# Routing with fewer TensorE products, low token parts on GpSimd, moved splits, and a third layer whose rows are turned before their root is known

## The chip, the cores and the metric

The kernel runs on one core of a Trainium2 chip. The metric is the device time of one execution in microseconds (us), the median of several runs; lower is better.

## What is computed

Two blocks of two layers each, on 256 tokens of 1024 numbers in float32. The first two layers (L = 0 and 1) mix a convolution, a differential attention and a pooling, and the next two (L = 2 and 3) a gated spatial mixer and a latent attention, both with an attention over a memory of 256 rows. Each layer ends in a hierarchical mixture of experts. The third layer (L = 2) begins with an RMS norm, a matrix product, and the norm of the memory's rows. Cut to what the change touches:

```python
mem_kv = rms_norm_2(mem, mem_norm_g) @ w_mem_kv
h = rms_norm_2(x, norm1_g[i])          # x * rsqrt(mean(x*x) + eps) * g
z = h @ w_in; uv = gelu(z[..., :2 * A_WIDTH]); q_mem = z[..., 2 * A_WIDTH:]
...
g_prob = softmax(t @ w_group + b_group)          # 4 groups
g_idx = argmax(g_prob)
e_logits = t @ w_expert + b_expert               # 4 groups x 4 or 8 experts
e_sel = the logits of the experts of group g_idx
top_w, top_i = top_k(softmax(e_sel), 2)
y = sum over the two of weight * expert(t)
```

## The kernel before

**Products.** A float32 product is made of three products of high and low parts (float32r): `three` (line 647) issues high x high, high x low and low x high. Weights come in units of 1 MB by DMA from SP's queue into a ring of four raw slots; ScalarE writes a unit's high part (line 1453), VectorE its low part (`split`, line 2053, two halves), and there are three places for split units. The low part's end frees the raw slot, and the next DMA of SP waits for that (line 405). A strip of a mixer is two units of 24 matmuls each. An expert is three units of 12 matmuls each.

**Turning.** Activations are transposed on TensorE (`turn`, line 665), ScalarE copies the transposed block out of PSUM as high part, and VectorE subtracts it for the low part. `turn_raw` (lines 1463 and 2070) does the same with a gain per row as scale.

**Head of the third layer.** TensorE takes four units of memory products (keys, then values, lines 1241 and 1242), whose operand XH3, XL3 lies in the same memory as the turned rows TH, TL. VectorE meanwhile finishes the norm of layer 1 (`("ln2", 1)`), measures the rows (`measure`, line 2136), waits for ScalarE's root, and scales the rows by root and gain into Y (`finish_rms`, line 2154). TensorE turns Y (line 1243) and starts the strip of memory queries (line 1245) when all four groups have their low parts. The order on every engine is written out by hand.

**Routing** (`experts(L)` on each engine). For L = 2 and 3 the rows after the mixer (x added on line 2763) are turned in two halves; TensorE takes the routing products over eight chunks (lines 728 and 730), the last four after the low parts of both last groups. ScalarE copies the logits, 72 x 256, out of PSUM. `turn_logits` (lines 738 and 739) turns them and sums the parts of high and low weights, by products with the identity in float32, two instructions each. VectorE (line 2205, then `first_best`) adds the bias and finds the best of four groups (OH4). `ranks` (lines 746 to 750) counts on TensorE how many tokens ahead of each one chose its group, in five float32 products of two instructions. VectorE meanwhile picks the group's scores (lines 2210 to 2218), then makes the key of each token and the selection matrix SP3 in six pieces (line 2234). TensorE gathers the tokens by SP3 (lines 770 and 771) from the high part HH (ScalarE) and the low part HL (VectorE, line 2186); ScalarE and VectorE take the gathered chunks out (lines 1533 and 2318). A split of a unit stands between selection and `two_best`; then come the low parts, `weights` and `table`, another split, and the copy of the gates (line 2385), on which the first activation of the first expert waits. L = 0 and 1 run the same steps between units of another product.

For L = 2 and 3 before, on VectorE:

```python
low_tokens(slice(0, 512), ("hh", L, 0))
rooted(("n2", L), TB)
low_tokens(slice(512, D), ("hh", L, 1))
...
done(("sel", L))
if L >= DEPTH:
    split()
...
else:
    two_best()
```

## Time and profile before

| | us |
|---|---|
| median of 3 runs | 1572.5 (1572.43 to 1573.7) |
| the profiled execution | 1575.8 |
| its span, first to last instruction | 1574.0 |

One core, mean granted TensorE clock 0.98 of full speed. TensorE's matmuls are busy for 1499.9 us of the span, its weight loads for 1228.4, VectorE 1316.9, ScalarE 1041.5, GpSimd 104.8. Matmuls overlap in the records, so the start of one to the start of the next says what it costs. In the timeline, a bracket behind a row gives the idle time of the engine ahead of it and what ended it.

### The profile page before, as it was taken

What the parts mean: (1) busy time and instruction counts of PE and PEld (TensorE: products, weight loads), DVE (VectorE), ACT (ScalarE), POOL (GpSimd) and SP (SyncE); (2) the same over time, 40 slices, a digit from 0 to 9 for tenths busy, and PEclk for the clock granted to TensorE, in tenths of its full rate; (3) what the DMA queues carried; (4) which work ended last, traced back from release to release, by engine and by line L of the source; (5) the groups of instructions that cost most, each with busy time, mean ns of one, the idle gap of its engine ahead of it and who ended that gap; (6) DMA issues with size and microseconds to landing.
All of it is one profiled execution on the core that took longest, in us unless ns stands there. A gap on an engine that the chain in (4) does not pass through costs nothing.

```text
span 1574.0 us, 21212 instructions
## 1 busy us (share of the span) xinstructions
PE 1499.9 (95%) x7150; PEld 1228.4 (78%) x7150; DVE 1316.9 (84%) x1970; ACT 1041.5 (66%) x1523; POOL 104.8 (7%) x204
## 2 busy tenths in 40 slices
PE   8999999979999999989989999999898989999998
PEld 5887877858878778778767888888787778888886
DVE  6778899877878998876678999889886789999897
ACT  4555677745646777648456777777586557787775
POOL 4020000030205000020110000000000000000000
PEclk9999999989999999999989999999999989999999
DMA  9435699974437899853557999999542439999996
GB/s 310 153 116 174 204 340 352 325 228 163 158 121 240 292 347 327 274 193 135 149 161 246 361 357 361 359 338 355 203 138 94 139 101 359 360 359 361 357 333 225
DMA packets 307792, 400.27 MB, mean 254 GB/s; under 512 B 16716, under 2 KB 221260, under 8 KB 307428
## 3 DMA queue, kind: packets, MB, share of 16 engines
q1 hardware_dynamic: 298500, 382.00, 73.1%
q0 software_dynamic: 9184, 16.91, 3.7%
q8 instruction: 58, 0.95, 0.2%
q14 instruction: 50, 0.41, 0.1%
HBM read 397.80 MB, written 1.05 MB: 253 GB/s over the span
## 4 chain that ended last, share of the span: by engine, by line
PE 70%; DVE 20%; ACT 4%; DMA 3%; issue 2%; SPq 0%; DVEq 0%; ACTq 0%; POOLq 0%
PE bank L648 19%; PE bank L649 19%; PE bank L650 19%; DVE w_lo_at L2053 8%; DMA raw_at<-in_moe_w_dram 3%; ACT w_hi_at L1453 1%; PE bank L796 1%; PE bank L665 1%; PE bank L823 1%; PE bank L965 1%; PE bank L770 1%; DVE uc_at L2635 1%; PE bank L771 1%; DVE t_lo_at L2075 1%; ACT probs_a_at L1690 0%
## 5 line engine op out<-in xcount | busy, mean ns | idle before, releaser
L2053 DVE TENSOR_TENSOR w_lo_at<-raw_at,w_hi_at 128x1024 fp32r<-128x1024 f32 (+1 forms) x730 | 853.8, 1213 | 91.4 <-ACT w_hi_at L1453 77.0
L1453 ACT ACTIVATE w_hi_at<-raw_at 128x1024 fp32r<-128x1024 f32 (+1 forms) x730 | 726.2, 1046 | 152.9 <-PE bank L650 69.7
L648 PE MATMUL bank<-w_hi_at,xs_hi_at 128*128 128x512 f32 x800 | 322.7, 403 | 4.0 <-DVE w_lo_at L2053 1.6
L650 PE MATMUL bank<-w_hi_at,xs_lo_at 128*128 128x512 f32 x800 | 313.6, 392 | 0.0
L649 PE MATMUL bank<-w_lo_at,xs_hi_at 128*128 128x512 f32 x800 | 313.5, 392 | 0.0
L648 PE MATMUL bank<-w_hi_at,t_hi_at 128*128 128x512 f32 (+3 forms) x528 | 211.4, 400 | 15.6 <-DVE t_lo_at L2065 7.8
L649 PE MATMUL bank<-w_lo_at,t_hi_at 128*128 128x512 f32 (+3 forms) x528 | 204.1, 387 | 0.0
L650 PE MATMUL bank<-w_hi_at,t_lo_at 128*128 128x512 f32 (+3 forms) x528 | 203.8, 386 | 0.0
L648 PEld LDWEIGHTS bank<-w_hi_at,xs_hi_at 128*128 128x128 f32 x800 | 150.2, 188 | 37.0 <-issue 3.1
L650 PEld LDWEIGHTS bank<-w_hi_at,xs_lo_at 128*128 128x128 f32 x800 | 150.2, 188 | 34.2
L649 PEld LDWEIGHTS bank<-w_lo_at,xs_hi_at 128*128 128x128 f32 x800 | 150.6, 188 | 29.2
L648 PE MATMUL bank<-w_hi_at,act_hi_at 128*128 128x512 f32 x384 | 153.1, 399 | 3.7 <-DVE act_lo_at L2344 3.4
L649 PE MATMUL bank<-w_lo_at,act_hi_at 128*128 128x512 f32 x384 | 152.8, 398 | 0.0
L650 PE MATMUL bank<-w_hi_at,act_lo_at 128*128 128x512 f32 x384 | 150.8, 393 | 0.0
L648 PEld LDWEIGHTS bank<-w_hi_at,t_hi_at 128*128 128x128 f32 x528 | 102.1, 193 | 40.8 <-issue 17.2
L650 PEld LDWEIGHTS bank<-w_hi_at,t_lo_at 128*128 128x128 f32 x528 | 102.2, 193 | 19.3
L649 PEld LDWEIGHTS bank<-w_lo_at,t_hi_at 128*128 128x128 f32 x528 | 102.4, 194 | 17.1 <-issue 0.5
L648 PEld LDWEIGHTS bank<-w_hi_at,act_hi_at 128*128 128x128 f32 x384 | 72.1, 188 | 24.5 <-issue 5.6
L650 PEld LDWEIGHTS bank<-w_hi_at,act_lo_at 128*128 128x128 f32 x384 | 72.1, 188 | 17.1
L649 PEld LDWEIGHTS bank<-w_lo_at,act_hi_at 128*128 128x128 f32 x384 | 72.2, 188 | 16.0
L1551 ACT ACTIVATE act_hi_at<-bank 128x256 fp32r<-128x256 f32 x96 | 36.6, 381 | 60.5 <-PE bank L823 59.9
L2339 DVE SCALAR_TENSOR_TENSOR glu_at<-silu_at,gate_sel_at,bank 128x256 f32<-128x256 f32 x96 | 45.7, 476 | 8.3 <-ACT silu_at L1543 7.8
(515 smaller groups left out, 1695.2 us busy)
## 6 DMA issues: line engine op xcount, KB each, us to landing
raw_at<-in_moe_w_dram SPq DMA_DIRECT2D x192, 512.0 KB, 5.7
raw_at<-in_moe_w_gate_dram SPq DMA_DIRECT2D x128, 512.0 KB, 5.7
raw_at<-in_moe_w_up_dram SPq DMA_DIRECT2D x128, 512.0 KB, 7.5
raw_at<-in_moe_w_down_dram SPq DMA_DIRECT2D x128, 512.0 KB, 6.1
raw_at<-in_w_in_dram SPq DMA_DIRECT2D x40, 512.0 KB, 4.9
raw_at<-in_a_w_in_dram SPq DMA_DIRECT2D x20, 512.0 KB, 4.4
raw_at<-in_w_out_dram SPq DMA_DIRECT2D x16, 512.0 KB, 4.2
raw_at<-in_ple_wg_dram SPq DMA_DIRECT2D x16, 512.0 KB, 5.1
```

What stands on the lines that cost most here:

```text
L648: pe.matmul(out, ah, bh, start=start, stop=False, skip_group_check=loose)
L649: pe.matmul(out, ah, bl, start=False, stop=False, skip_group_check=loose)
L650: return pe.matmul(out, al, bh, start=False, stop=stop, skip_group_check=loose)
L665: ins = pe.transpose(BK[b][:, c * T + tb * P:c * T + tb * P + P], block_, IDENT)
L770: pe.matmul(o, HH[:, tb, a], SP3[:, tb, :], start=tb == 0, stop=False)
L771: ins = pe.matmul(o, HL[:, tb, a], SP3[:, tb, :], start=False, stop=tb == 1)
L796: ins = pe.matmul(BK[2 * tb + half][:, :], ST[:, tb * P:(tb + 1) * P], y[:, half * 512:half * 512 + 512], start=first and y is YH, stop=False,
L823: ins = pe.transpose(BK[6 + e % 2][:, f * P:(f + 1) * P], GLU[:, f * P:(f + 1) * P], IDENT)
L1453: act.activation(WH[:, s.part(), a], RAW[:, s.slot(), a], ACT.Copy).then_inc(hi_half[i], 1)
L1551: act.activation(AH[e % 2][:, :, :], BK[6 + e % 2][:, 0:256].rearrange("p (c t) -> p c t", t=P), ACT.Copy).then_inc(*m.ah.tick())
L2053: dve.tensor_tensor(WL[:, s.part(), a], RAW[:, s.slot(), a], WH[:, s.part(), a].bitcast(F32), ALU.subtract).then_inc(split_half[i], 1)
L2339: dve.scalar_tensor_tensor(GLU[:, :], SIL[:, :], gate, BK[6 + e % 2][:, 256:512], ALU.mult, ALU.mult).then_inc(*m.glu.tick())
```

## The change

- Head of the third layer: the rows are turned as they are (X, not Y), the first half of them between the two units of the second memory strip. The gain is a scale per chunk in `turn_raw` (eight columns GC1, loaded by eight small DMAs in place of one broadcast row); the root is kept in KEY and applied as scale where the products leave PSUM (gelu and the copies of the memory queries). VectorE's statistics follow the eviction of the memory keys and one split. The strip starts when the first two groups have their low parts.
- Routing: the logits of high and low weights are turned by two transposes, and their sum is made on VectorE. The counting products are four, in float32r, with constants copied by ScalarE (COUNT). The last four chunks of the routing products wait group by group for L = 2 and 3.
- VectorE's chain from ranks to key is rearranged; the selection is two operations of 384 columns for L = 2 and 3 (from IOTA3, made ahead by three operations), each with its own signal. For L = 2 and 3 the group's scores come behind the selection, and the split behind it moves in two halves to the middle and the end of the gathered low parts.
- For L = 2 and 3 GpSimd makes the low parts of the tokens, and TensorE waits for them ahead of the gather.
- ScalarE for L = 2 and 3: the split behind the group softmax's exponential moves up between the two halves of turned rows; the root is taken behind the logits' copy, and a root of a zero ahead of it all loads the table.

```diff
+            def low_tokens(L):
+
+                for half in range(2):
+                    a = slice(512 * half, 512 * half + 512)
+                    pool.wait_ge(*act_ready.at(("hh", L, half)))
+                    pool.tensor_tensor(HL[:, :, a], X[:, :, a], HH[:, :, a].bitcast(F32), ALU.subtract)\
+                        .then_inc(*pool_ready.tick(("hl", L, half)))
+            low_tokens(2)
...
+                def logits(chunks):
+
+                    for c in chunks:
+                        pe.matmul(BK[6][0:2 * N, 0:T], RWHL[:, c, 0:2 * N], TH[:, h_at + c, :], start=c == 0, stop=False,
+                                  skip_group_check=True)
+                        ins = pe.matmul(BK[6][0:N, 0:T], RWHL[:, c, 0:N], TL[:, h_at + c, :], start=False, stop=c == DC - 1,
+                                        skip_group_check=True)
+                    return ins
+
+                if L >= DEPTH:
+                    logits(range(4))
+                    turn(("h1", L), X, DC, [dve_ready.at(("mixed", L, 1))], groups=(2, 3), banks=(4, 5, 4, 5))
+                    pe.wait_ge(*turn_lo.at((("h1", L), 2)))
+                    logits((4, 5))
+                    pe.wait_ge(*turn_lo.at((("h1", L), 3)))
+                    logits((6, 7)).then_inc(*small_ready.tick(("logits", L)))
+                else:
+                    logits(range(DC)).then_inc(*small_ready.tick(("logits", L)))
...
-                        o, part = BK[7][:, tb * P:tb * P + N], LGT[0:2 * N, tb * P:tb * P + P]
-                        pe.matmul(o, part, IDENT[0:2 * N, 0:N], start=True, stop=False)
-                        ins = pe.matmul(o, part, IDENT[0:2 * N, N:2 * N], start=False, stop=True)
+                        ins = pe.transpose(BK[7][:, tb * P:tb * P + 2 * N], LGT[0:2 * N, tb * P:tb * P + P],
+                                           IDENT[0:2 * N, 0:2 * N])
...
+                    R, lower, ones = BK[6], COUNT[:, 0:P], COUNT[:, P:2 * P]
+                    pe.matmul(R[:, 0:8], lower, OH4[:, :, :].rearrange("p b g -> p (b g)"), start=True, stop=False,
+                              skip_group_check=True)
+                    pe.matmul(R[:, 4:8], ones, OH4[:, 0, :], start=False, stop=True, skip_group_check=True)
+                    pe.matmul(R[:, 8:12], ones, OH4[:, 0, :], start=False, stop=False, skip_group_check=True)
+                    pe.matmul(R[:, 8:12], ones, OH4[:, 1, :], start=False, stop=True, skip_group_check=True)\
...
+                    pe.wait_ge(*pool_ready.at(("hl", L, 1)))
                 for c, b in enumerate(GATHER):
                     claim(b)
                     o, a = BK[b][:, 0:3 * P], slice(c * P, c * P + P)
                     for tb in range(TB):
+                        if c == 0:
+                            pe.wait_ge(*dve_ready.at(("sel", L, tb)))
...
-            strip((2, 3), (evac_a.at("mem_v"), evac_d.at("mem_v")), src=(XH3, XL3))
-            turn(("n1", 2), Y, DC, [dve_ready.at(("norm1", 2))])
-            pe.wait_ge(*turn_lo.at((("n1", 2), 3)))
-            strip((0, 1), (evac_a.at("qm2"), evac_d.at("qm2")))
+            strip((2, 3), (evac_a.at("mem_v"), evac_d.at("mem_v")), src=(XH3, XL3),
+                  between=lambda: turn(("n1", 2), X, DC, [dve_ready.at(("ln2", 1))], groups=(0, 1), banks=N1_BANKS))
+            turn(("n1", 2), X, DC, [], groups=(2, 3), banks=N1_BANKS)
+            pe.wait_ge(*turn_lo.at((("n1", 2), 1)))
+            strip((0, 1), (evac_a.at("qm2"), evac_d.at("qm2")), lambda: pe.wait_ge(*turn_lo.at((("n1", 2), 3))))
...
+                    act.activation(RT[:, 0:1], ZERO, ACT.Sqrt)
                     for half in range(2):
                         turn_raw(("h1", L), (2 * half, 2 * half + 1), H_AT[L], GAIN[L], (4, 5, 4, 5))
                         act.wait_ge(*dve_ready.at(("mixed", L, half)))
                         a = slice(512 * half, 512 * half + 512)
                         act.activation(HH[:, :, a], X[:, :, a], ACT.Copy).then_inc(*act_ready.tick(("hh", L, half)))
-                    root(("n2", L), 2)
+                        if half == 0:
+                            split()
                     act.wait_ge(*small_ready.at(("logits", L)))
                     act.activation(LGT[0:2 * N, :], BK[6][0:2 * N, 0:T], ACT.Copy).then_inc(*act_ready.tick(("logits", L)))
+                    root(("n2", L), 2)
...
-                ch.go(act.activation(UV[:, 0, a:a + 512], BK[banks[0]][:, :], ACT.Gelu))
-                act.activation(UV[:, 1, a:a + 512], BK[banks[1]][:, :], ACT.Gelu).then_inc(*evac_a.tick(key))
+                ch.go(act.activation(UV[:, 0, a:a + 512], BK[banks[0]][:, :], ACT.Gelu, scale=KEY[:, 0:1]))
+                act.activation(UV[:, 1, a:a + 512], BK[banks[1]][:, :], ACT.Gelu, scale=KEY[:, 1:2])                   .then_inc(*evac_a.tick(key))
...
-            root(("n1", 2), 2)
             used(first, 1)
             act.wait_ge(*dve_ready.at("mem_root"))
             act.activation(MK[:, 0, :], BK[4][:, :], ACT.Copy, scale=RSM[:, 0:1]).then_inc(*evac_a.tick("mem_k"))
             split()
+            root(("n1", 2), 2)
             used(first, 3)
+            act.wait_ge(*params_in["cols2"].at(0))
+            turn_raw(("n1", 2), range(4), 0, 0, N1_BANKS, GC1)
             act.activation(MV_[:, 0, :], BK[2][:, :], ACT.Copy, scale=RSM[:, 0:1]).then_inc(*evac_a.tick("mem_v"))
-            turn(("n1", 2), DC, TH)
...
+                    for g in range(3):
+                        go(dve.tensor_scalar(IOTA3[:, g * P:g * P + P], IOTA, 128.0 * g, None, ALU.add))
...
-                        go(dve.scalar_tensor_tensor(LG[:, tb, 0:N], lt[:, tb, 0:N], RS[:, tb:tb + 1], BROW[:, 0:N],
+                        go(dve.scalar_tensor_tensor(LG[:, tb, 0:N], lt[:, tb, N:2 * N], RS[:, tb:tb + 1], BROW[:, 0:N],
+                                                    ALU.mult, ALU.add))
+                    sync()
+                    for tb in range(TB):
+                        go(dve.scalar_tensor_tensor(LG[:, tb, 0:N], lt[:, tb, 0:N], RS[:, tb:tb + 1], LG[:, tb, 0:N],
...
+                if L < DEPTH:
+                    scores_of_group()
+                    split()
+                oh4 = OH4[:, :, :].bitcast(F32)
+                first4, over4 = (bc(x.unsqueeze(1), [P, TB, 4]) for x in (FIRST4, OVER4))
+                go(dve.tensor_tensor(r4[:, :, 8:12], oh4, first4, ALU.mult))
+                go(dve.tensor_tensor(r4[:, :, 12:16], oh4, over4, ALU.mult))
                 sync()
-                for tb in range(TB):
-                    go(dve.tensor_reduce(FS[:, tb, 0:E], r3[:, tb, 0:4 * E].rearrange("p (g e) -> p e g", g=4), X_AXIS, ALU.add))
-                if L < DEPTH:
-                    split()
+                go(dve.tensor_reduce(V[6], r4[:, :, 8:12], X_AXIS, ALU.add))
+                go(dve.tensor_reduce(V[7], r4[:, :, 12:16], X_AXIS, ALU.add))
...
+                go(dve.tensor_scalar(OVER[:, :], BK[6][:, 8:12], 128.0, None, ALU.is_gt))
+                do(dve.tensor_tensor(r4[:, :, 0:4], ranks, oh4, ALU.mult))
+                do(dve.tensor_reduce(V[8], r4[:, :, 0:4], X_AXIS, ALU.add))
+                go(dve.scalar_tensor_tensor(V[7], V[8], 128.0, V[7], ALU.is_ge, ALU.mult))
+                do(dve.tensor_tensor(V[6], V[8], V[6], ALU.add))
+                do(dve.tensor_tensor(KEY[:, :], V[6], V[7], ALU.add))
+                for tb in range(TB):
+                    if L >= DEPTH:
+                        go(dve.tensor_scalar(SP3[:, tb, :], IOTA3[:, :], KEY[:, tb:tb + 1], None, ALU.is_equal))
+                    else:
+                        for g in range(3):
+                            go(dve.tensor_scalar(SP3[:, tb, g * P:g * P + P], IOTA, 128.0 * g, KEY[:, tb:tb + 1], ALU.add,
+                                                 ALU.is_equal))
+                    done(("sel", L, tb))
...
+                    scores_of_group()
                     two_best()
...
+                    if c == 4 and L >= DEPTH:
+                        split_part(0)
                     dve.wait_ge(*xh_ready.at((L, c)))
                     low_part(XL3[:, c, :], BK[b][:, 0:3 * P], XH3[:, c, :], c).then_inc(*xl_ready.tick((L, c)))
                 if L < DEPTH:
                     split()
+                else:
+                    split_part(1)
+                    s.unit += 1
...
-            measure(X)
-            finish_rms(("n1", 2), None, GROW1, ("norm1", 2))
             used(first, 1)
             dve.tensor_scalar(MK[:, 1, :], BK[5][:, :], RSM[:, 1:2], None, ALU.mult).then_inc(*evac_d.tick("mem_k"))
             split()
+            measure(X)
+            mean_squares()
+            variance(("n1", 2))
             dve.wait_ge(*params_in["cols2"].at(0))
             for i in range(2):
                 go(dve.tensor_tensor(MEMG[:, i:i + 1], GQK[:, 2 * i:2 * i + 1], GQK[:, 2 * i + 1:2 * i + 2], ALU.mult))
             go(dve.tensor_tensor(GNK[:, 2:3], GNK[:, 0:1], GNK[:, 1:2], ALU.mult))
+            rooted(("n1", 2), TB)
+            do(dve.tensor_copy(KEY[:, :], RS[:, 0:TB]))
+            done(("rstd", 2))
             used(first, 3)
+            turn_raw(("n1", 2), range(4), 0, 0, N1_BANKS, GC1)
             dve.tensor_scalar(MV_[:, 1, :], BK[3][:, :], RSM[:, 1:2], None, ALU.mult).then_inc(*evac_d.tick("mem_v"))
-            turn(("n1", 2), DC, TH, TL)
...
```

## Rows read from the trace of the kernel before

**Rows 1.** The page, part 1: busy us (share of the span) xinstructions.

```profile
PE 1499.9 (95%) x7150; PEld 1228.4 (78%) x7150; DVE 1316.9 (84%) x1970; ACT 1041.5 (66%) x1523; POOL 104.8 (7%) x204
```

**Rows 2.** TensorE's waits: waited for, us in total, times, longest us.

```profile
PE bank L648 <- DVE t_lo_at L2065: 7.8, 4, 4.1
```

**Rows 3.** Timeline of TensorE, 686 to 694: start us, us, work [idle before].

```profile
686.69 0.66 PE L665 MATMUL bank<-consts_at,y_at 128*128 128x128 f32 x4 [1.12 <-DVEq L2045]
687.54 1.53 PE L665 MATMUL bank<-consts_at,y_at 128*128 128x128 f32 x12 [0.19 <-DVE mem_k_at L2830]
...
693.14 0.79 PE L648 MATMUL bank<-w_hi_at,t_hi_at 128*128 128x512 f32 x1 [4.08 <-DVE t_lo_at L2065]
```

**Rows 4.** Timeline of VectorE, 684 to 708.

```profile
684.07 2.48 DVE L2154 SCALAR_TENSOR_TENSOR y_at<-x_at,rs_at,gain_at 128x1024 f32<-128x1024 f32 x2
...
690.54 2.47 DVE L2065 TENSOR_TENSOR t_lo_at<-bank,t_hi_at 128x512 fp32r<-128x512 f32 x4
...
706.92 0.69 DVE L2755 COPY uv_at<-bank 128x512 f32<-128x512 f32 x1 [7.08 <-PE bank L650]
```

**Rows 5.** Windows: busy (x) of PE, PEld, DVE, ACT, POOL; clock, DMA, GB/s.

```profile
200.00:230.00 30.00, 29.27 (x130) 23.45 (x129) 28.67 (x35) 23.00 (x28) 0.00 (x0) 1.00 1.04 348
692.00:700.00 8.00, 6.86 (x19) 5.46 (x20) 7.25 (x10) 4.27 (x17) 4.44 (x9) 0.58 0.84 264
900.00:950.00 50.00, 50.00 (x222) 40.35 (x221) 46.65 (x55) 39.82 (x49) 0.00 (x0) 1.00 1.07 359
```

**Rows 6.** Timeline of ScalarE, 805 to 808 (L = 2).

```profile
805.37 1.57 ACT L1469 ACTIVATE t_hi_at<-bank,gain_cols_at 128x256 fp32r<-128x256 f32 x4 [2.81 <-PE bank L665]
806.81 1.07 ACT L1495 ACTIVATE tok_hi_at<-x_at 128x1024 fp32r<-128x1024 f32 x1
```

**Rows 7.** Timeline of VectorE, 812 to 835 (L = 2).

```profile
812.44 0.42 DVE L2205 SCALAR_TENSOR_TENSOR logits_at<-bank,rs_at,bias_row_at 128x36 f32<-128x36 f32 x2 [1.25 <-PE bank L739]
...
816.33 0.17 DVE L2225 SCALAR_TENSOR_TENSOR rd_at<-bank,base_at 128x8 f32<-128x8 f32 x1 [1.31 <-PE bank L750]
...
817.27 1.27 DVE L2234 TENSOR_SCALAR sel_at<-consts_at,key_at 128x128 fp32r<-128x128 f32 x6
...
818.76 2.36 DVE L2053 TENSOR_TENSOR w_lo_at<-raw_at,w_hi_at 128x1024 fp32r<-128x1024 f32 x2 [0.23 <-DVE sel_at L2234]
...
823.86 4.29 DVE L2318 SCALAR_TENSOR_TENSOR xs_lo_at<-bank,gain_cols_at,xs_hi_at 128x384 fp32r<-128x384 f32 x8 [0.19 <-DVE v_at L2246]
...
834.25 0.18 DVE L2385 COPY gate_sel_at<-bank 128x30 f32<-128x30 f32 x1
```

**Rows 8.** Timeline of SP's queue, 834 (L = 2).

```profile
834.36 0.88 SPq L405 DMA_DIRECT2D raw_at<-in_moe_w_down_dram  x2
```

**Rows 9.** Timeline of TensorE, 807 to 815 (L = 2).

```profile
807.96 0.49 PE L728 MATMUL bank<-t_hi_at,rw_hl_at 128*72 128x256 f32 x1 [2.19 <-DVE t_lo_at L2075]
...
810.41 0.64 PE L738 MATMUL bank<-consts_at,logits_t_at 72*128 72x36 f32 x2 [0.47 <-ACT logits_t_at L1498]
...
814.00 0.59 PE L746 MATMUL bank<-oh_at,consts_at 128*128 128x4 f32 x2 [1.66 <-DVEq L2045]
```

**Rows 10.** Timeline of TensorE at 832: products of ten columns.

```profile
832.02 0.25 PE L789 MATMUL bank<-gate_lo_at,sel_at 128*128 128x10 f32 x1
832.13 0.25 PE L788 MATMUL bank<-gate_hi_at,sel_at 128*128 128x10 f32 x1
```

**Rows 11.** Timeline of VectorE, 1263 to 1267 (L = 3).

```profile
1263.23 0.16 DVE L2128 TENSOR_TENSOR rs_at<-mv_at 128x2 f32<-128x2 f32 x1
...
1265.07 1.23 DVE L2186 TENSOR_TENSOR tok_lo_at<-x_at,tok_hi_at 128x1024 fp32r<-128x1024 f32 x1
...
1266.48 0.42 DVE L2205 SCALAR_TENSOR_TENSOR logits_at<-bank,rs_at,bias_row_at 128x36 f32<-128x36 f32 x2 [0.19 <-PE bank L739]
```

**Rows 12.** GpSimd by line: names, shapes xcount | busy us, mean ns | idle.

```profile
L568 POOL MEMSET pool_w_at<- 128x256 f32 x2 | 0.7, 331 | 0.0
```

**Rows 13.** Timeline of VectorE at 171 (L = 0).

```profile
171.13 1.29 DVE L2291 TENSOR_TENSOR sg_at<-bank,row_at 128x512 f32<-128x512 f32 x2 [1.57 <-PE bank L650]
```

More of the change, by code:

```diff
@@ L723, in experts @@
                 h_at = H_AT[L]
-                for c in range(DC):
-                    if c == 4 and L >= DEPTH:
-                        turn(("h1", L), X, DC, [dve_ready.at(("mixed", L, 1))], groups=(2, 3), banks=(4, 5, 4, 5))
-                        pe.wait_ge(*turn_lo.at((("h1", L), 3)))
-                    pe.matmul(BK[6][0:2 * N, 0:T], RWHL[:, c, 0:2 * N], TH[:, h_at + c, :], start=c == 0, stop=False,
-                              skip_group_check=True)
-                    ins = pe.matmul(BK[6][0:N, 0:T], RWHL[:, c, 0:N], TL[:, h_at + c, :], start=False, stop=c == DC - 1,
-                                    skip_group_check=True)
-                ins.then_inc(*small_ready.tick(("logits", L)))
+                def logits(chunks):
[14 more added lines that the diff above has]
+                    logits(range(DC)).then_inc(*small_ready.tick(("logits", L)))
                 def turn_logits():
@@ L1461, in turn, with turn_raw @@
                        .then_inc(*turn_hi.tick((key, g)))
-            def turn_raw(key, groups, base, gain, banks):
+            def turn_raw(key, groups, base, gain, banks, cols=GC):
                 for g in groups:
@@ L1841, in _ @@
             used(first, 5)
-            copy(UV[:, 0, 2048:2560], BK[0][:, :], "qm2")
+            act.wait_ge(*dve_ready.at(("rstd", 2)))
+            act.activation(UV[:, 0, 2048:2560], BK[0][:, :], ACT.Copy, scale=KEY[:, 0:1]).then_inc(*evac_a.tick("qm2"))
             turn("mk", 4, MKT, banks=(4, 5))
@@ L2068, in turn, with turn_raw @@
                        .then_inc(*turn_lo.tick((key, g)))
-            def turn_raw(key, groups, base, gain, banks):
+            def turn_raw(key, groups, base, gain, banks, cols=GC):
                 for g in groups:
@@ L2239, in two_best @@
+                for tb in range(TB):
+                    if L >= DEPTH:
+                        go(dve.tensor_scalar(SP3[:, tb, :], IOTA3[:, :], KEY[:, tb:tb + 1], None, ALU.is_equal))
[4 more added lines that the diff above has]
+                    done(("sel", L, tb))
                 def two_best():
@@ L2783, in end_mixer @@
                 variance(("n2", L))
-            def finish_rms(key, rows_key, gain, name, while_waiting=None):
-                mean_squares()
-                variance(key)
-                if while_waiting is not None:
-                    while_waiting()
-                rooted(key, TB)
-                if rows_key is not None:
-                    dve.wait_ge(*rows_in.at(rows_key))
-                scale_rows(Y, X, gain)
-                done(name)
             def mem_negmax(L, r, banks):
```

85 lines of the change are left out of this document (36 added, 49 removed).

## Prediction

> **What bounds the kernel now.** I read the page first. TensorE is busy for 95% of the span [rows 1], so the end moves only where TensorE does less or waits less, and where the wait that takes the old one's place ends earlier. The list of TensorE's waits names a place that this change touches: products waiting for the low parts of turned rows, 4.1 us at the longest [rows 2]. I then followed the timeline at the head of the third layer [rows 3, 4] and through the routing of the third and fourth layers (L = 2 and 3). Last, the windows: the granted clock is 0.58 from 692 to 700 us, against 1.00 in the experts, where the transfers run at 359 GB/s and TensorE is never idle [rows 5]. There the weights and TensorE go at the same pace, so a gain ahead of the experts survives only if the stream of weights starts earlier too.
>
> **Part 1, head of the third layer.** Now: the last memory product ends at 685.57 (1.12 us ahead of the first transpose), 16 transposes take until about 689.1, and the layer's first product starts at 693.14 after 4.08 us of waiting [rows 3]. The cause is a chain on VectorE: statistics, root, scaling of the rows (2.48 us), then four subtractions of 2.47 us together behind ScalarE's copies [rows 4].
> The scaling goes: its root becomes a scale operand of copies out of PSUM that run anyway, at no cost. The rows are turned as they are. Half of the transposes (8 at 0.13, 1.05 us) stand between the two units of the second memory strip, which so ends 1.05 later, at 686.6; that is work moved, not added. The high parts must still wait for this end, because they overwrite the operand of the memory products. VectorE's statistics move behind one eviction (0.7 us [rows 4]) and one split of a unit (2.4 us [rows 7]), 3.1 in all: the root that was ready just ahead of 684.07 [rows 4] is ready at about 686.9, 0.3 behind the memory products. From 686.95 ScalarE makes four chunks (1.57 us [rows 6]), VectorE follows with the last two (0.85), and with the handshakes the strip starts on half of its chunks at 686.95 + 1.57 + 0.97 = 689.5, which is 3.65 earlier. The other half is ready 1.7 us later, under 5.5 us of products.
> The two units of this strip now take from 693.14 to the eviction at 706.92 [rows 3, 4], 13.7 us; at the pace of the experts (222 matmuls in 50 us [rows 5]), their 48 take 10.8, with the changeovers 11.1. The clock is low in that stretch, behind gaps of 1.12, 0.19 and 4.08 us with only transposes between. The new gap is about 1.9 us, and I expect the clock to stay up: 2.65 more. What is late next is the split of the unit behind the strip, which hangs on the norm of the memory keys and moves little; I put some 1 us between its end and TensorE's need of it. I take 6.2 of 6.3.
>
> **Part 2, routing of L = 2 and 3.** The end of this chain is not the gather of tokens but the copy of the gates on VectorE at 834.25 [rows 7]: the first activation and with it the experts' pipeline hang on it, and the split just ahead of it frees the slot for the DMA issued at 834.36 [rows 8]. So I sum along VectorE, for L = 2:
> - Logits: two chunks of the last four go ahead of the last wait; 4 products at 0.21 fewer behind 807.96 [rows 9]: 0.85.
> - Turning the logits: 8 instructions from 810.41 to the read at 812.44 [rows 7, 9] become 2 transposes, about 0.45 and the same handshake: 1.45. Together the read comes at 810.15.
> - The low half is now added on VectorE: two more operations like the two that take 0.42 [rows 7]; 0.45 lost.
> - Ranks: 10 instructions from 814.00 to the read at 816.33 [rows 7, 9] become 4 single-pass products. A short one starts every 0.11 at full clock [rows 10], up to 0.21 at the low one: 1.25 to 1.6 gained, 1.25 taken, since they fall into the low clock as before. The new multiplications and sums run under this wait; without it they would cost 0.5. From ranks to key there are as many steps as before (0.94 [rows 7]).
> - Selection: six of 0.21 [rows 7] become two of 384 columns, 0.27 to 0.47 each: 0.4 gained on VectorE. TensorE starts after the first, 0.8 sooner.
> - The group's scores leave the cover of the ranks' wait and follow the selection: six operations and three handshakes, 1.05 lost, and 0.1 for one more handshake in the selection.
> - The split of 2.36 at 818.76 [rows 7] moves between and behind the low parts of the gather. It is ahead of the gates' copy either way: nothing. The gathered low parts end sooner, so the first expert's products start about 4.3 earlier, and TensorE gives that back in waits for gates and for the first activation, down to what VectorE gained. The DMA that this split releases on SP's queue comes some 4 us later, but its unit is used four units on; the release behind it, which starts the unbroken stream, moves with the gates' copy.
> - ScalarE's split moves up into the 2.81 us in which it waited for transposes [rows 6] and takes 2.0 of them; the root's table is loaded ahead. Nothing.
> Sum: 0.85 + 1.45 - 0.45 + 1.25 + 0.4 - 1.05 - 0.1 = 2.35; 2.2 taken. For L = 3 the start differs: there VectorE's own second low-part subtraction (1.23, until 1266.3) held the logits, read at 1266.48 [rows 11]; without it and with the shorter turn they are read at about 1264.7, 1.8 sooner; the other terms cancel to 0.05. 1.8 taken.
>
> **The low parts on GpSimd** are priced by no row. Bounds: 1.23 us per half (the same subtraction on VectorE [rows 11]) and some 4 us (three streams at a MEMSET's 0.33 per 256 elements, for 1024 [rows 12]). I take 2.5, nearer to the row of the same operation. Half 1 starts behind ScalarE's copy at 807.95 [rows 6] and ends at 810.5; TensorE wants it at 814.7. At either end it is covered. Ahead of it on GpSimd's queue stand only issues of DMAs that were released tens of microseconds before, and the eight more gain columns of the second layer fall into its long idle stretch.
>
> **Part 3, L = 0 and 1.** TensorE is dense here, so its instructions count: 8 for the turn at 0.115 become 2, and 10 for the ranks become 4: 1.3 us. VectorE gets about 0.7 more, and had 1.57 us to spare before it takes the second sum at 171.13 [rows 13]. Later it is busy for 28.7 of 30 us [rows 5]. I take 1.0 per layer; bounds 0 and 1.3.
>
> **Sum.** 6.2 + 2.2 + 1.8 + 2.0 = 12.2, of which I take 12.0. The profiled run took 1575.8, 1.8 more than its span; the median of the three is 3.3 below it. 1574.0 - 12.0 + 1.8 - 3.3 = 1560.5.
>
> **Rivals.**
> GpSimd and VectorE meet: half 1 of the low parts starts about when VectorE begins the two small operations behind the statistics (1263.23 at L = 3 [rows 11]). If these wait until GpSimd is done, the root comes 2.5 us late, of which 1.8 reach the logits at L = 3 and, behind TensorE's longer path, 1.25 at L = 2. For it: both have operands only in SBUF and begin within 0.3 us of each other. Against it: no row shows GpSimd computing beside VectorE. 12.0 - 3.0 = 9.0: 1563.5. The Trainium skill states such a rule in "SBUF — State Buffer", section "SBUF: two separate sides": a VectorE operation with two SBUF inputs and a GpSimd operation that reads SBUF exclude each other, and the loser waits for the whole instruction. By the Trainium skill's "GPSIMD Engine Reference", section "Elementwise — side-by-side cycle accounting", a two-input add of 2048 elements takes 4.5 us there; a half would be 2.25 us (an estimate) and the loss about 2.6.
> The clock falls at the head of the third layer all the same, since a gap of 1.9 us beside 1 us of transposes is left: 1563.1.
> L = 0 and 1 give nothing, because VectorE is the bound behind the routing and got more to do: 1562.5.
> Slower than before: TensorE now waits for GpSimd ahead of the gather. Half 0 can start at 802.6 and both must be done by 814.7, so from 6 us per half each further us costs 4 over the two layers; from 9 us per half (over 7 times VectorE's) all is lost, and at 10 the time is 1576.
>
> **Chances.** Forecast 0.42; GpSimd against VectorE 0.27; clock 0.11; first two layers 0.10; two of these at once (up to 1566) 0.06; GpSimd too slow 0.04. The range is 1557.5 (ranks, the first layers and the clock in the gathers at their better ends) to 1566. A change of 0.2% (3.1 us) is about what can be told from none: faster 0.94, same 0.02, slower 0.04.
>
> **What would show it.** Right: a gap of about 1.9 us between the memory products with their transposes and the third layer's first product, and a granted clock of 1.00 there; at L = 2, the time from the last added x to the gates' copy 2.3 shorter; the small operations behind the statistics at 0.16. Wrong: one of these at 2 us (GpSimd), a clock under 1 at the new gap, TensorE in the experts waiting for weights more than now, or TensorE waiting for the low parts ahead of the gather.

## The result, and the profile of the changed kernel

| | before | changed |
|---|---|---|
| median of six runs each | 1572.47 us (1568.24 to 1574.63) | 1566.72 us (1564.71 to 1567.96) |
| the profiled execution | 1575.78 | 1564.71 |

The ratio of the medians is 0.9967 (95%: 0.9953 to 0.9981): 5.75 us faster, half of the 12.0 forecast. The two profiled executions stand 11.1 apart, near the forecast. That of before was slower than all six of its runs, that of the changed kernel is the fastest of its six. So there are two questions: what each part gave, and why profile and median differ.

The page of the changed kernel, part 1 [rows 1], and the first of TensorE's waits (waited for: us in total, times, longest us) [rows 2]:

```profile
PE 1491.0 (95%) x7102; PEld 1220.2 (78%) x7102; DVE 1318.1 (84%) x1989; ACT 1044.5 (67%) x1533; POOL 117.9 (8%) x215
```

```profile
PE bank L769 <- DVEq L2077: 7.2, 2, 3.6
...
PE bank L662 <- DVE t_lo_at L2107: 2.9, 2, 2.1
```

TensorE's 4.1 us at the head are now 2.1. But the ranks (L769) wait 3.6 us for the best group (1.66 before [rows 9]), where the forecast had shortened the way behind this wait.

Head of the third layer, timeline of TensorE [rows 3]:

```profile
684.31 1.03 PE L679 MATMUL bank<-consts_at,x_at 128*128 128x128 f32 x8
...
687.40 0.49 PE L662 MATMUL bank<-w_hi_at,t_hi_at 128*128 128x512 f32 x1 [2.06 <-DVE t_lo_at L2107]
```

From the last x added in layer 1 to the first product of the third layer it is 687.40 - 662.46 = 24.94 us, before 693.14 - 664.50 = 28.64: 3.70 earlier. The windows (columns as in [rows 5]) show the clock behind the gap:

```profile
688.00:691.30 3.30, 3.30 (x9) 2.59 (x8) 3.30 (x6) 3.30 (x11) 0.00 (x0) 0.50 0.03 11
692.00:700.00 8.00, 8.00 (x36) 6.55 (x36) 4.03 (x6) 2.79 (x8) 0.00 (x0) 1.00 0.58 176
```

It fell to 0.50 (1.2 GHz) behind 2.06 us of idling. A piece of time at 0.50 like this one is called a stretch from here on.

Routing of L = 2, VectorE, then GpSimd [rows 7]:

```profile
801.73 2.20 DVE L2163 TENSOR_TENSOR rs_at<-mv_at 128x2 f32<-128x2 f32 x1
803.96 0.16 DVE L2165 SCALAR_TENSOR_TENSOR rs_at<-mv_at,rs_at 128x2 f32<-128x2 f32 x1
...
804.65 0.42 DVE L2237 SCALAR_TENSOR_TENSOR logits_at<-bank,rs_at,bias_row_at 128x36 f32<-128x36 f32 x2
...
807.71 0.16 DVE L2272 TENSOR_SCALAR over_at<-bank 128x4 f32<-128x4 f32 x1 [0.51 <-PE bank L773]
```

```profile
796.44 2.38 POOL L641 TENSOR_TENSOR tok_lo_at<-x_at,tok_hi_at 128x1024 fp32r<-128x1024 f32 x1 [10.74 <-ACT tok_hi_at L1524]
801.56 2.35 POOL L641 TENSOR_TENSOR tok_lo_at<-x_at,tok_hi_at 128x1024 fp32r<-128x1024 f32 x1 [2.74 <-ACT tok_hi_at L1524]
```

An operation on two numbers per lane takes 2.20 us and ends at 803.93; GpSimd's subtraction ends at 803.91. At L = 3 it is 2.21. This is the sign that the forecast had named for its first rival.

**Stages.** Boundaries are starts of rows on VectorE: the last row in which a mixer adds to x, the logits' read, the gates' copy. "To its end" starts at the gates' copy. The end of L = 1 is the last instruction that adds to x (664.50 in a); for L = 0 and L = 2 the first of the last two rows that do so is taken (329.16 and 1113.79 in a), in all columns alike. Letters: a = first profile before, b = e1, c = e9 (before, with edits in the fourth mixer alone); p = first profile of the changed kernel, q = e2, r = e12. A star: over 2 us more time at 0.50 in the stage than the least of the six.

| stage, us | a | b | c | p | q | r |
|---|---|---|---|---|---|---|
| L = 0, mixer's end to gates' copy | 53.87* | 53.18 | 55.18* | 52.76* | 52.87* | 52.14 |
| L = 0, to its end | 142.09 | 141.83 | 143.15* | 143.01* | 143.14* | 142.96* |
| L = 1, mixer's end to gates' copy | 54.06 | 53.94 | 54.09 | 52.73 | 52.72 | 52.69 |
| L = 1, to its end | 153.09 | 151.54 | 151.82 | 152.83* | 152.83* | 152.88* |
| end of layer 1 to last x added, third mixer | 138.79* | 137.84 | 137.87 | 134.43 | 134.40 | 134.41 |
| L = 2, x added to logits' read | 9.15* | 7.94 | 8.05 | 7.76 | 7.76 | 7.76 |
| L = 2, to gates' copy | 21.81 | 21.80 | 21.81 | 21.67 | 21.74 | 21.66 |
| fourth mixer (untouched) | 144.59* | 144.82* | - | 142.56 | 142.60 | 142.66 |
| L = 3, x added to logits' read | 8.10 | 7.92 | 9.15* | 7.77 | 7.77 | 7.77 |
| L = 3, to gates' copy | 22.24* | 21.81 | 22.15* | 21.51 | 21.51 | 21.51 |

Where the stretches are alike, the change gives 1.05 (L = 0), 1.3 (L = 1), 3.4 (head), 0.25 (L = 2) and 0.45 (L = 3): 6.45 us. But the first two of these are not kept where before lacks a stretch. Behind the gates' copy of L = 0 and 1 the changed kernel has a stretch in all three profiles. From the mixer's end to the layer's end L = 1 takes 205.5 us in b and 205.6 in p, q and r; L = 0 takes 195.0 in b, and 195.8, 196.0 and 195.1 in p, q and r. Against b the stages so give 4.1 us in all, from L = 2 and 3. Where before has the stretch behind L = 0 too (c), that layer's saving stays.

### The profile page after: what moved, and what is told of

It is laid out like the page before. It is cut to its first block, busy times and chain, and to the rows that moved or that the text cites. A ratio compares the mean times of both kernels' runs of the same rounds, so it can differ in the third digit from the quotient of the medians.

```text
span 1562.9 us, 21164 instructions
## 1 busy us (share of the span) xinstructions
PE 1491.0 (95%) x7102; PEld 1220.2 (78%) x7102; DVE 1318.1 (84%) x1989; ACT 1044.5 (67%) x1533; POOL 117.9 (8%) x215
## 3 DMA queue, kind: packets, MB, share of 16 engines
HBM read 397.28 MB, written 1.05 MB: 255 GB/s over the span
## 4 chain that ended last, share of the span: by engine, by line
PE 75%; DVE 19%; ACT 3%; issue 2%; DMA 0%; DVEq 0%; ACTq 0%; POOLq 0%
PE bank L662 21%; PE bank L663 21%; PE bank L664 21%; DVE w_lo_at L2085 6%; PE bank L822 2%; PE bank L679 1%; PE bank L849 1%; PE bank L991 1%; ACT w_hi_at L1480 1%; DVE t_lo_at L2107 1%; DVE uc_at L2690 1%; PE bank L796 1%; PE bank L797 1%; ACT probs_a_at L1719 0%; DVE x_at L2517 0%
```

## The experiments

All were compared with the kernel before on the same chip. Profiled time and median are given; the profile is one of the executions.

**Both kernels again.** No edit.

> The kernel before, unchanged, profiled once more. Theory A (the profiled execution of before was an unlucky one): its profile had 1575.8 us where the median of its six executions is 1572.5, and beyond the stretches at 0.50 that every execution must have it had more of them (6.83 us at the head of the third layer, 13.65 in each of the two gatherings, 3.41 at 1135.55 and again at 1190.16). Another profile of it should then be 2 to 4 us shorter, and the difference should lie in stretches at clock 0.50 that are missing or shorter, while the busy stretches between them last the same to 0.1 us. Theory B (the profile is typical, and the profiling itself adds about 3 us): the stages last the same to 0.3 us everywhere, and the profiled time lies about 3 us above the median of the others again.

Median 1571.28 of 12, ratio 1.0002; profiled 1569.75, its span 1568.0 against 1574.0. Theory A: the difference lies in the stages with a star, and in layer 1's experts (151.54 us, 153.09 in a, both at clock 1.00), where the cause is open. In a all eight products that turn the logits of L = 2 fell into the low clock; in b it fell at 805.53, only the last few of them were in it, and VectorE's second subtraction held the read, as at L = 3 [rows 11]:

```profile
805.16 1.23 DVE L2186 TENSOR_TENSOR tok_lo_at<-x_at,tok_hi_at 128x1024 fp32r<-128x1024 f32 x1
806.42 0.42 DVE L2205 SCALAR_TENSOR_TENSOR logits_at<-bank,rs_at,bias_row_at 128x36 f32<-128x36 f32 x2
```

> The changed kernel, unchanged. Its profiled execution of 1564.7 was the fastest of six, with a median of 1566.7. Theory A (which stretches fall to 0.50 differs from one execution to the next, and the sum of 11.1 us between the two profiles holds some 3 us of such luck in the one and 2 in the other): the median stays at 1566 to 1567.5, and a new profile at 1566 to 1568 shows one or two more stretches at 0.50 than the old one, each worth about 1.7 us where TensorE is dense. Theory B (the gain is real at about 11 and the median of the first six was a chance): the median comes near 1564.5.

Median 1564.67 of 6 (1559.12 to 1566.24), ratio 0.9947 (0.9931 to 0.9964). The stages repeat to 0.15 us with the stretches at the same places, as theory A has it, but the median is theory B's.

> The changed kernel, unchanged, beside the three others on the same chip: 1564.7 to 1566.7 by the two medians so far. If which stretches fall to 0.50 goes by where an execution happens to stand, a third profile repeats the stages of the first two wherever it has the same stretches, to 0.2 us, and differs by 1.2 to 2 us for each stretch that is there or not.

Median 1568.02 of 12, ratio 0.9966 (0.9953 to 0.9979): above the forecast and the two earlier ones, and against theory B. Its stages repeat, less the stretch near 142 us, whose lack is worth 0.7. The three medians of the changed kernel are 5.75, 7.5 and 4.4 below before. Over all executions the means are 1566.1 (24 runs) and 1572.0 (103): 5.9, beside 6.45 and 4.1 from the stages. That the mean lies between them does not prove either: two of the 24 executions took 1559.1 us at a mean granted clock of 0.988 (the others 0.980 to 0.984), where none of the 103 of before took less than 1567.2. No profile fell on such an execution, so what is different in it is open.

**Head alone.** The kernel before with part 1 only.

> The kernel before with part 1 alone (third layer's rows turned without the root). Forecast: 6.2 us less. The two profiles give 4.35 between the end of layer 1 and the third layer's memory queries, because the clock fell to 0.50 for 3.41 us at the new gap too. Theory A (the head is worth 3.65 for the earlier start and 0.7 for a stretch at 0.50 that is one half as long): median 3.5 to 4.5 us under before, 1568 to 1569; the profile shows the first memory query about 2.1 us behind the last transpose and 0.50 in a stretch that begins within 1 us of it. Theory C (part of the head's gain is given back later, in the strips and splits behind it): under 3 us by the median although the third layer's first product starts 3.7 us earlier.

Median 1569.14 of 12, ratio 0.9979 (0.9968 to 0.9990), 3.05 us. End of layer 1 to last x added: 134.46, 3.4 less than b. Nothing is given back behind it in this profile. By the stages this is theory A; the median, 3.05 us, lies just under A's 3.5 and just above C's 3, and its interval (1.6 to 5.0 us) holds both.

**GpSimd behind the mean squares.**

```diff
                     pool.wait_ge(*act_ready.at(("hh", L, half)))
+                    if half == 1:
+                        pool.wait_ge(*dve_ready.at(("var", ("n2", L))))
```

> The changed kernel; GpSimd begins the second half of the low parts only behind the two small operations of the mean squares on VectorE (one wait more, on the signal that releases the root). In the changed kernel the first of these took 2.20 us (L = 2) and 2.21 (L = 3) instead of 0.16, and ended within 0.03 us of GpSimd's subtraction of 2.35. Theory L (a VectorE operation with two operands in SBUF stands still while GpSimd computes on SBUF): both take 0.16 again, the logits are read about 1.4 us earlier, limited by the turned logits, GpSimd runs some 0.5 us later and meets at most one small operation of the best group, and the median falls by 2 to 2.8 us under the changed kernel. Theory M (the slow operation is one with a cause of its own, such as its place behind the statistics): it still takes 2.2 us, or the subtraction on GpSimd does not matter for it, and the median moves by less than 0.5.

Median 1560.61 of 6 (1555.05 to 1567.47), ratio 0.9924 (0.9900 to 0.9948), 4.1 under e2, more than forecast, with executions from 1555 to 1567. Both small operations are back at 0.16 at both layers, and x added to logits' read is 6.31 and 6.32 (7.76 and 7.77). Theory L, by the rows. The run was repeated:

> The changed kernel with GpSimd's second half behind the mean squares, once more: its six executions lay in two groups, 1555 to 1558 and 1563 to 1567.5, with a median of 1560.6. Theory L (2 x 1.45 us for the stall, and luck about it): the median is 2 to 3.5 us under that of the unchanged changed kernel, run beside it; the spread stays. Theory T (its good median was luck): under 1 us of difference.

Median 1563.64 of 6, ratio 0.9935, 4.4 under e12. The same stages, 6.31 and 6.32. VectorE, then GpSimd, at L = 2:

```profile
802.36 0.16 DVE L2165 TENSOR_TENSOR rs_at<-mv_at 128x2 f32<-128x2 f32 x1
802.55 0.16 DVE L2167 SCALAR_TENSOR_TENSOR rs_at<-mv_at,rs_at 128x2 f32<-128x2 f32 x1
803.42 0.17 DVE L2187 RECIPROCAL rs_at<-rt_at 128x2 f32<-128x2 f32 x1 [0.70 <-ACT rt_at L1513]
803.83 0.42 DVE L2239 SCALAR_TENSOR_TENSOR logits_at<-bank,rs_at,bias_row_at 128x36 f32<-128x36 f32 x2 [0.25 <-PE bank L763]
...
804.74 0.16 DVE L2206 TENSOR_REDUCE v_at<-logits_at 128x2 f32<-128x8 f32 x1
804.93 0.35 DVE L2207 TENSOR_TENSOR ra_at<-logits_at,v_at 128x8 f32<-128x8 f32 x1
805.32 0.17 DVE L2208 TENSOR_TENSOR ra_at<-ra_at,consts_at 128x8 f32<-128x8 f32 x1
```

```profile
802.92 2.34 POOL L643 TENSOR_TENSOR tok_lo_at<-x_at,tok_hi_at 128x1024 fp32r<-128x1024 f32 x1 [3.46 <-DVEq L2183]
```

Beside GpSimd (802.92 to 805.26) the reciprocal, the logits (first operand in PSUM) and the reduction take their usual time. Only the operation with two operands in SBUF stretches, from 0.17 to 0.35, until 805.28.

> The changed kernel with GpSimd behind the mean squares, unfilled, beside the other two on the same chip. Its two medians so far are 1560.6 and 1563.6, 11.6 and 8.8 us under before; by the stages it should be 6.5 + 2.9 = 9.4 under before, 1563 (1561.5 to 1564.5).

Median 1564.87 of 9, ratio 0.9957 (0.9940 to 0.9974): just above the forecast range, and 6.3 under before where 9.4 was forecast. Mean over the three: 1563.2 (21 runs), 2.9 under the changed kernel's 1566.1. That fits 2 x 1.45, but with this spread the runs alone would allow 0.8 to 5.0 us; the size comes from the rows.

**Low parts on VectorE again.** The subtractions stand on VectorE as before the change, GpSimd has none.

> The changed kernel, with the low parts of the tokens on VectorE at the places of the kernel before (half 0 ahead of the root, half 1 behind it, 1.23 us each), and nothing of them on GpSimd. Theory L (GpSimd's half 1 holds the mean squares and costs 1.4 us per layer): the root is no longer late, but the second subtraction holds the logits instead; in the undisturbed profile of the kernel before the last added x comes 7.9 us ahead of the logits read at L = 2, in the changed kernel 7.76, with GpSimd behind the squares 6.3. I expect 7.8 to 7.9 here, so that moving the low parts to GpSimd in the way of the change was worth 0.1 us per layer and in the other way 1.5: median within 1 us of the changed kernel's 1564.7 to 1566.7. Theory N (the routing gains little for another reason, the wait for the ranks or the gates): the interval stays under 7 us and the median falls as with the subtraction behind the squares.

Median 1566.16 of 10, ratio 0.9960 (0.9943 to 0.9977). x added to logits' read: 7.81 and 7.81. So the move to GpSimd, as the change makes it, is worth 0.05 us per layer; made behind the squares, 1.5. The median says nothing against it: 6.0 below before, as far as the changed kernel's.

**GpSimd's second half twice.**

> The changed kernel with the second half of the low parts computed twice on GpSimd (the same values written again): 4.75 us of GpSimd in place of 2.35, and nothing else. Theory L (the two-operand operation on VectorE waits for the end of a whole GpSimd instruction): VectorE gets through between the two, or not at all. If a lock is held per instruction, the first small operation takes 2.2 us and the second, which begins about when GpSimd's second instruction does, another 2.3; the logits are read 2.4 us later than in the changed kernel, at both layers, and the end comes 4 to 5 us later. Theory P (one stall only): the first takes 2.2 us, the next none, and the end moves by less than 1 us, since TensorE wants the low parts 5.3 us after they are done.

One run, 1563.80. The logits' read does not move (7.77, 7.77). GpSimd, then VectorE:

```profile
797.74 2.35 POOL L642 TENSOR_TENSOR tok_lo_at<-x_at,tok_hi_at 128x1024 fp32r<-128x1024 f32 x1 [2.73 <-ACT tok_hi_at L1528]
800.16 2.34 POOL L645 TENSOR_TENSOR tok_lo_at<-x_at,tok_hi_at 128x1024 fp32r<-128x1024 f32 x1
```

```profile
797.90 2.21 DVE L2167 TENSOR_TENSOR rs_at<-mv_at 128x2 f32<-128x2 f32 x1
800.14 0.16 DVE L2169 SCALAR_TENSOR_TENSOR rs_at<-mv_at,rs_at 128x2 f32<-128x2 f32 x1
...
801.93 0.60 DVE L2209 TENSOR_TENSOR ra_at<-logits_at,v_at 128x8 f32<-128x8 f32 x1
```

The stall ends with the first instruction (800.09). The second small operation begins 0.02 us ahead of GpSimd's second one and gets through; the next with two SBUF operands ends at 802.53, GpSimd at 802.50. Price of the doubling: 0.43 us (logits to gates' copy at L = 3 21.95, not 21.51). My expectation of 2.4 more for the logits' read was wrong, since the second small operation got through; theory P's one stall became two.

**Old products in the first two layers.**

```diff
                     for tb in range(TB):
+                        if L < DEPTH:
+                            o, part = BK[7][:, tb * P:tb * P + N], LGT[0:2 * N, tb * P:tb * P + P]
+                            pe.matmul(o, part, IDENT[0:2 * N, 0:N], start=True, stop=False)
+                            ins = pe.matmul(o, part, IDENT[0:2 * N, N:2 * N], start=False, stop=True)
+                        else:
...
```

and the five counting products and the one copy of the logits of before likewise.

> The changed kernel, with the products for turning the logits and for the ranks of L = 0 and 1 as they were before (8 and 10 instructions for 2 and 4), and the one copy of the logits; L = 2 and 3 as changed. Forecast: 1.0 us per layer is lost again. The profiles show otherwise: from the mixer's end to the gates' copy of L = 0 the kernel before takes 53.2 us, the changed one 52.8 to 52.9, and in the experts behind it the changed one loses 1.2 again in a stretch at 0.50 near 186 to 190 us, which two profiles of it have and two of before have not. Theory R (fewer products leave TensorE more idle just ahead of the first activation, and the clock falls there): without the change the stretches at 186 and 510 us are gone, and the median is the same or up to 2 us lower. Theory S (they depend on where an execution happens to stand, not on the change): they may come or not; layer 0 from the mixer's end to the gates' copy takes 0.4 us more, and the median is 0 to 1 us higher.

Median 1567.19 of 10, ratio 0.9964 (0.9949 to 0.9979). Mixer's end to gates' copy: 55.38 at L = 0 against 54.07 in e6 and e7, which have the same stretches there, and 54.05 at L = 1 against 52.7: 1.3 per layer, where I had expected 0.4. So ahead of the gates' copies the shorter products are worth 1.3.

Theory R is half met. The stretch near 188 us stays, and e9 has one there in the kernel before. But the one near 510 us is gone. TensorE's first product of the first expert and the windows behind it at L = 1, changed kernel, then e8:

```profile
510.38 0.64 PE L849 MATMUL bank<-consts_at,glu_at 128*128 128x128 f32 x2 [0.79 <-DVE glu_at L2394]
510.50:513.90 3.40, 3.40 (x10) 2.72 (x11) 3.40 (x4) 2.27 (x3) 0.00 (x0) 0.50 0.93 281
```

```profile
514.27 0.44 PE L863 MATMUL bank<-consts_at,glu_at 128*128 128x128 f32 x2 [0.79 <-DVE glu_at L2406]
514.40:517.80 3.40, 3.40 (x17) 2.80 (x18) 3.40 (x4) 2.57 (x5) 0.00 (x0) 1.00 0.89 287
```

Layer 1's experts take 151.26 us in e8 and 152.83 in p. Over all profiles, a stretch stands there in none of the six with the old products and in nine of the eleven with the new ones (e6 and e7 lack it, and the one near 466 us too). At L = 0 it is two of six and ten of eleven. So at L = 1 this stretch comes with the change and takes back what the products gave. It does not come from a longer gap, as theory R had it: the gap ahead is 0.79 us in both. Why the clock falls behind it in one kernel and not in the other stays open. The runs fit a small net worth: by the means e8 is 5.3 us below before and the changed kernel 5.9, which is too near to tell from each other.

**Filled gaps.** Products without use, in TensorE's gaps.

```diff
             turn(("n1", 2), X, DC, [], groups=(2, 3), banks=N1_BANKS)
+            claim(0)
+            for i in range(2):
+                pe.matmul(BK[0][:, :], IDENT, X[:, i, 0:512], start=True, stop=True)
```

> The changed kernel with two products without use (128 x 512, float32, into a bank that the strip overwrites) in TensorE's gap between the transposes of the third layer's rows and its first product (685.34 to 687.40 in the changed kernel, of which 2.06 us idle). Theory K (the stretch at 0.50 behind the gap comes from the gap): the clock stays at 1.00 from 686 to 692 and the time falls by 1.7 us, less what the products overrun the gap (0 to 0.3). Theory Q (the short transposes ahead of the gap are enough for the fall, or the stretch moves to the next gap): a stretch at 0.50 is still there within 5 us of the same place, and the median stays within 0.7 us of the changed kernel's.

Median 1564.26 of 6, ratio 0.9957 (0.9941 to 0.9974). No stretch at the head, which takes 132.81 us. That proves nothing: e6, unfilled and with its first stretch at 140.9 where e7 has 140.7, has none either (132.86). The gap shrank from 2.06 to 0.36.

> The kernel before with six products without use (128 x 512, float32, 0.94 us each in an earlier run): three in TensorE's gap of 3.3 us between the two units of the fourth layer's query strip, three in its gap of 3.7 us ahead of the turned keys. The change does not touch this mixer, yet it took from 142.6 to 146.5 us in the profiles so far, by how many stretches at 0.50 lie behind these two gaps. Theory K (the stretches come from the gaps, and which execution has them is luck): the mixer takes 142.6 or less, no stretch at 0.50 lies between 1125 and 1195 us, and the median falls by 1.5 to 3 us. Theory Q (filling does not help, they come from elsewhere in the mixer): the median stays within 0.7 us.

Median 1573.38 of 12, ratio 1.0010 (0.9998 to 1.0023): no gain. The first gap shrank from 3.31 to 0.75 and no stretch follows; the second kept its 3.63 us, since the filler waited for a bank (4) until the gap was over and then ran on the path, 5.3 us (1186.16 to 1191.45) in a stretch at 0.50. My error in the edit.

> The same with useless products in three gaps: two at the head of the third layer, three and three in the fourth layer's mixer. Theory K: the head (from the end of layer 1 to the first added x of the third layer's mixer) takes 132.8 us as in the two profiles without a stretch at 0.50 there (134.4 with one), the fourth layer's mixer 142.6 or less; the spread is narrower, and the median 2 to 4 us lower than without the products, 1556 to 1559: below both kernels. Theory Q: no difference in the median above 1 us, and 0.50 returns within 5 us of the filled gaps.

Median 1565.23 of 6, ratio 0.9955, above e10 and not 2 to 4 us under it, with the same error (4.2 us on the path). The head is clean evidence here: e10 has its first stretches where e11 does, at 142.4 and 186.8. Unfilled (e10), then filled (e11):

```profile
688.60:691.80 3.20, 3.20 (x9) 2.43 (x8) 3.20 (x6) 3.20 (x11) 0.00 (x0) 0.50 0.03 11
```

```profile
688.60:692.00 3.40, 3.40 (x16) 2.78 (x15) 3.40 (x6) 3.38 (x11) 0.00 (x0) 1.00 0.03 11
```

134.43 against 132.86 us for the stage. Then with the second filler in a free bank (2):

> The kernel before with three useless products in each of two gaps of the fourth layer's mixer, the second three now into a bank that comes free 0.6 us after the gap's start (in the earlier version they waited for a bank until the gap was over). The gap of 3.7 us should shrink to some 0.9 in two pieces, with no product behind it. Theory K (stretches at 0.50 follow the gaps): the fourth layer's mixer takes 141 to 142.6 us, where the kernel before showed 144.6 and 144.8 with two stretches in it and the changed one 142.6 with one, and the median falls by 1.5 to 3.5 us. Theory Q: the mixer still takes 144 or more, and the median stays within 0.7.

Median 1569.59 of 12 (1567.18 to 1571.43), ratio 0.9988 (0.9978 to 0.9999): 1.6 us. The mixer takes 142.59 without a stretch at 0.50. The two stretches of b, and the same windows in e13:

```profile
1130.00:1133.00 3.00, 3.00 (x8) 2.31 (x8) 2.64 (x6) 1.92 (x10) 0.00 (x0) 0.50 0.66 216
1184.50:1187.50 3.00, 2.47 (x10) 2.01 (x9) 1.29 (x3) 2.43 (x5) 0.00 (x0) 0.50 0.26 99
```

```profile
1130.00:1133.00 3.00, 2.76 (x12) 2.30 (x13) 3.00 (x5) 1.12 (x7) 0.00 (x0) 1.00 0.17 49
1184.50:1187.50 3.00, 1.72 (x13) 1.43 (x12) 1.33 (x4) 2.50 (x5) 0.00 (x0) 1.00 0.30 115
```

Behind the second gap a stretch stands in all 13 profiles in which it is not filled, and in neither of the two with this filler (e13, e14). Such a stretch alone costs nothing (142.6 in p, q, r); both cost 2.0 to 2.2 in a and b, 1.4 in e15, and where one lasts twice as long the mixer takes 145.7 to 146.5 (e4, e7, e10).

> The variant with GpSimd behind the mean squares, with the head's gap and both gaps of the fourth layer's mixer filled, the last one now in a free bank. Theory K: head to first added x 132.8 us, fourth mixer 141 to 142.6; median 2 to 5 us under the unfilled variant beside it, 1556 to 1560. Theory Q: within 1 us of the unfilled variant.

Median 1561.61 of 6 (1560.01 to 1562.46), ratio 0.9934 (0.9917 to 0.9952); head 132.79, mixer 142.60. It is 3.3 under e15 beside it and below both kernels, and above the 1556 to 1560 that I had expected. The standard deviation of the runs is 1.0 us, 3.1 in e15. The filling narrows the spread from both sides: five of the 21 unfilled executions took 1555 to 1558.3, less than any filled one (1560.0), and the mean of the filled ones, 1561.4, is 1.8 under that of all 21.

## Why the prediction missed

- **The sum was made against an execution slower than the median.** "The median of the three is 3.3 below it" was subtracted after stages of that execution had been costed. Terms that came from its extra stretches (head, L = 2's turned logits) are part of the 3.3: counted twice. The profile's 1575.78 lies 3.8 above the mean of 103 runs.
- **Head, 6.2 forecast, 3.4 measured.** The earlier start is right: 3.65 forecast, 3.70 measured; the gap 1.9 against 2.06. "I expect the clock to stay up: 2.65 more" failed: 0.50 followed in nine of ten profiles with this gap unfilled. A head without it gives 132.8 us, 1.6 more. Before usually has as much of it (b, c) as the changed kernel; only profile a had twice as much. This is the largest term that failed, and it was a rival with 0.11.
- **L = 2, 2.2 forecast, 0.25 measured.** 0.85 + 1.45 ahead of the read was read where the turned logits fell into the low clock. Otherwise VectorE's second subtraction held the read (b), and in the changed kernel the stalled mean squares hold it. With the stall gone it is 7.94 - 6.31 = 1.63. Behind the read the terms sum as said: 0.05 forecast, 0.1 measured; the ranks' way from start to read went from 2.33 to 1.06 us (1.25 forecast), the displaced scores took it back.
- **L = 3, 1.8 forecast, 0.45 measured.** The bound was named rightly, what came in its place was not: GpSimd.
- **The rival on GpSimd and VectorE was right**, with 0.27: 3.0 us forecast, 2 x 1.45 measured. The operation did begin within 0.3 us of GpSimd's. GpSimd's own price was 2.34 to 2.40 (2.5 forecast), never waited for ahead of the gather. The Trainium skill states in "SBUF — State Buffer", section "SBUF: two separate sides", that a VectorE operation with two SBUF inputs and a GpSimd operation that reads SBUF lock each other out for a whole instruction. The runs agree: 2.20 us for 0.16, until GpSimd's instruction ended, and no other kind of operation in these rows was held.
- **L = 0 and 1, 2.0 forecast, 1.05 + 1.3 measured** ahead of the gates' copies, at equal stretches. It was not VectorE that took it back, as the rival had it, but the clock: a stretch behind the copies costs 1.1 to 1.3 us at L = 0 and 1.0 to 1.6 at L = 1, and against b nothing is left of the saving at either layer in p, q and r. The forecast had no term for it, and its rival's "nothing" came near for another reason.

So 12.2 became 3.4 + 0.25 + 0.45 = 4.1, with 2.35 more that the stretches behind the first two layers' routing take back in these profiles; the runs' mean says 5.9. Where in the executions without a profile the rest comes from is not shown. The profiles' 11.1 hold 2.0 from the untouched fourth mixer and the other stretches of profile a. That they came near 12 is luck and confirms nothing of the sum.

## What to carry to other kernels

Before a saving is costed in a stage, take two or three profiles of the same kernel: a term that stands in one execution's stretch of low clock is luck, and must not be counted once in the stage and again in the step to the median. Follow a saving to the end of its layer: 1.3 us saved ahead of a gap were gone behind it, where the clock now fell. When work moves to GpSimd, list which VectorE operations with two SBUF operands can begin while it runs, and start it behind the ones on the path. A gap on TensorE can cost more than its idle time. Where it does, a few useless products in a bank that is already free, never one that is waited for, kept the clock up here and narrowed the spread.

## What the runs showed of the hardware

- A VectorE operation of 0.16 us on two SBUF operands took 2.2 us beside a GpSimd subtraction and ended 0.02 to 0.03 us behind it; a reciprocal (0.17), a reduction (0.16) and operations with a PSUM operand (0.42 for two) did not stretch. A waiting VectorE operation got in between two GpSimd instructions only 0.07 us apart.
- Executions of one unchanged kernel differ in which gaps of TensorE a stretch at 0.50 follows. Gap lengths are the same to 0.1 us; 2.1 us at the head was followed by one in nine profiles of ten. A kernel that reaches the same gap of 0.79 us by a shorter way can have a stretch behind it that the other has not (L = 1: nine of eleven profiles against none of six). Single stretches cost from 0 (covered) to 1.6 us, and the runs of the kernel before spread over 1567.2 to 1578.1 us.
